# Down slabs of the second and later expert pairs loaded through ScalarE's DMA queue instead of SyncE's

## The chip, the cores and the metric

The kernel runs on one core of a Trainium2 chip. The metric is the device time of one execution in microseconds, the median over repeated executions. Nothing is shared with other cores.

## What is computed

A two-layer decoder trunk in float32 over one sequence of 256 tokens and width 1024. Layer 0 mixes with a Mamba-2 block, layer 1 with a dilated attention of 16 heads; each layer ends with a mixture of gated-MLP experts (4 groups of 8, two experts chosen for each token), and each part is followed by a layer norm. The part that matters here is the mixture, cut to its core:

```
hid = silu(t @ gate_w[g]) * (t @ up_w[g])           # per expert 1024 -> 512
out = out + (hid * gates[:, g]) @ down_w[g]         # per expert 512 -> 1024
```

gate_w, up_w and down_w of one expert are 1024 x 512, 1024 x 512 and 512 x 1024 floats: 2 MB each.

## The kernel before

The mixture works on items: an item is an expert with up to 64 of the tokens that chose it, and an expert with more tokens has several items. Items are done in pairs. A pair takes one half of TensorE's columns for each of its two items, so each weight matrix is streamed through TensorE once per item. The inputs of this case give 16 pairs in layer 0 and 13 in layer 1, 29 in all. The number is known only on the chip: the list of items and the count of further pairs are read from the tile `small` into registers, and each engine runs a loop of its own over the pairs.

A weight matrix is a slab of 128 partitions x 4096 floats (2 MB). Slabs live in `ring`, which has six slots; slab number j uses slot j modulo 6. A pair has six slabs, in this order: gate, gate, up, up, down, down. So each kind of slab always returns to the same two slots, and a slot is loaded again as soon as its slab of the pair before has been consumed. Two kinds of semaphore keep the order: `w_used` counts slabs that TensorE has consumed, and one `w_full` for each slot counts what has landed in it. SyncE does nothing but wait on `w_used` and issue loads, all on its own DMA queue.

TensorE's order in the loop over pairs (`expert_pair`, body for pair q): it turns the slot tables of pair q (lines 631 and 633), gathers the tokens of pair q+1 (L602), turns the hidden values (L639), then computes down of pair q (L662), gate of pair q+1 (L612), adds up the outputs of pair q (`combine`, L653 and L654), and computes up of pair q+1 (L612 again). So the slabs are consumed in the order down(q), gate(q+1), up(q+1), down(q+1). ScalarE evicts PSUM in two halves after down (L1073, one for each 512 columns), applies the silu after gate (L1058), and otherwise waits. VectorE works beside it.

After the loop of layer 0 SyncE loads the slabs of attention (kv_w, q_w, o_w), one for every two slots. Before both loops it loads the first pair's six slabs early, from a guess of the two likeliest experts.

Of the kernel before, what the change touches and what calls it, by code (L numbers as in the profile page):

```python
# [37 lines left out]
E = 32  # L38
# [5 lines left out]
RING = 6  # L44
# [10 lines left out]
J_MOE0 = J_OUT + 8  # L55
# [20 lines left out]
def program(nc, x, xT, consts, rows, in_w, out_w, kv_w, q_w, o_w, bias_pack, gate_w, up_w, down_w,  # L76
            ln_g, ln_b, out):
    ctx = ExitStack()
    with ctx:
        def sem(name):  # L80
            return ctx.enter_context(nc.semaphore(name))
# [118 lines left out]
        small = ctx.enter_context(nc.sbuf_tensor("small", [P, 2, NITEM + 1], mybir.dt.int32))  # L200
# [8 lines left out]
        w_full = [sem(f"w_full{i}") for i in range(RING)]  # L209
# [53 lines left out]
        def slab(w, i, k):  # L263
            return w[i].rearrange("p (k n) -> p k n", k=k)

        def wide(j):
            return ring[:, j % RING, :].rearrange("p (k n) -> p k n", k=KD)

        def tall(j):
            return ring[:, j % RING, :].rearrange("p (k n) -> p k n", k=4)  # L270
# [14 lines left out]
        def further_pairs(eng, L):  # L285

            return eng.value_load(small[0:1, L, NITEM:NITEM + 1], min_val=3, max_val=NITEM // 2 - 3)

        def first_two(eng, L):

            return [eng.value_load(first[0:1, L, i:i + 1], min_val=0, max_val=E - 1) for i in range(2)]
# [7 lines left out]
        @block.sync  # L299
        def _(sp):  # L300

            sp.dma_start(hT[:, :, :], xT).then_inc(x_in, 16)
            sp.dma_start(wide(0)[:, :, 0:P], slab(in_w, 0, KD)[:, :, 0:P]).then_inc(x_in, 16)

            def load(j, shape, src, pairs=None):
                if j >= RING:
                    n = j - RING + 1
                    sp.wait_ge(w_used, n if pairs is None else pairs * 6 + n)
                sp.dma_start(shape(j), src).then_inc(w_full[j % RING], 16)

            def load_pair(L, base, q, experts):

                for i, (w, shape) in enumerate(((gate_w, wide), (gate_w, wide), (up_w, wide), (up_w, wide),
                                                (down_w, tall), (down_w, tall))):
                    j = base + i
                    sp.wait_ge(w_used, q * 6 + (j - RING + 1))
                    k = 4 if shape is tall else KD
                    src = w[L, bass.ds(experts[i % 2], 1)].rearrange("e p (k n) -> p (e k) n", k=k)
                    sp.dma_start(shape(j), src).then_inc(w_full[j % RING], 16)

            def load_moe(L, base, before):

                sp.wait_ge(moe[L]["first"], L + 1)
                load_pair(L, base, before, first_two(sp, L))
                sp.wait_ge(moe[L]["route"], L + 1)
                further = further_pairs(sp, L)
                with sp.Fori(0, further) as p:
                    e = [sp.value_load(small[0:1, L, bass.ds(p * 2 + 2 + i, 1)], min_val=0, max_val=E - 1)
                         for i in range(2)]
                    load_pair(L, base, p + (before + 1), e)  # L330
                return further + (before + 1)

            for j, shape, src in pre:
                if j:
                    load(j, shape, src)
                else:
                    sp.dma_start(wide(0)[:, :, P:512], slab(in_w, 0, KD)[:, :, P:512]).then_inc(w_full[0], 16)
                    sp.dma_start(cst[:, :], consts).then_inc(c_in, 16)
            pairs0 = load_moe(0, J_MOE0, 0)
            for j, shape, src in mid:  # L340
                load(j, shape, src, pairs0)
            load_moe(1, J_MOE1, pairs0)
            for t in range(TB):
                sp.wait_ge(h_final[t], 1)
                sp.dma_start(out[0, t * P:(t + 1) * P, :], h[:, t, :]).then_inc(out_done, 16)
            sp.wait_ge(out_done, 16 * TB)
# [9 lines left out]
        def consumed(eng, base, q, before, n):  # L356

            eng.wait_ge(w_used, (q if before is None else before + q) * 6 + (base + n))
# [3 lines left out]
        def high_chunk(act, j, c, pairs=None):  # L362
            if c == 0:
                filled(act, j, pairs)
                n = j + 1 - RING + 1
                act.wait_ge(w_used, n if pairs is None else pairs * 6 + n)
            nc.scalar.activation(split_ring[:, (j + 1) % RING, c * CH:(c + 1) * CH],  # L367
                                 ring[:, j % RING, c * CH:(c + 1) * CH], ACT.Copy).then_inc(w_full[(j + 1) % RING], 4)
# [27 lines left out]
        def _(pe):  # L396
# [228 lines left out]
            def expert_pair(L, base, q, before, following):  # L625
# [19 lines left out]
                def combine(c):  # L645

                    if c == 0:
                        pe.wait_ge(m["selT"], q + 1)
                    pe.wait_ge(m["y_high"], q * 2 + (c + 1))
                    pe.wait_ge(m["y_low"], q * 2 + (c + 1))  # L650
                    cc = slice(c * 512, (c + 1) * 512)
                    for t, _, b in COMBINE[2 * c:2 * c + 2]:
                        mm(bank[b][:, :], selT[:, t * P:(t + 1) * P], y_high[:, cc], start=True, stop=False)  # L653
                        mm(bank[b][:, :], selT[:, t * P:(t + 1) * P], y_low[:, cc], start=False,  # L654
                           stop=True).then_inc(m["comb"], 1)
# [260 lines left out]
        def _(act):  # L916
# [133 lines left out]
            def copy_exT(m, n):  # L1050
                act.wait_ge(m["gathered"], n * 2 - 1)
                A(exT[:, 0:4, :], bank[0][:, :].rearrange("p (k c) -> p k c", k=4),
                  ACT.Copy).then_inc(m["exT_a"], 1)

            def expert_pair(m, base, q, before, following):
                consumed(act, base, q, before, 2)
                act.wait_ge(m["hid"], q + 1)
                A(silu_g[:, :], bank[2][:, :], ACT.Silu).then_inc(m["silu"], 1)  # L1058
                split_next = not following and base == J_MOE0
                act.wait_ge(m["slot_gate"], q + 1)  # L1060
                act.wait_ge(m["added"], q * 4 + 1)
                A(selT, bank[7][:, 0:S], ACT.Copy).then_inc(m["selT"], 1)  # L1062
                if following:
                    copy_exT(m, q + 2)
                for c in range(2):
                    if c == 1 and split_next:
                        for chunk in (0, 1):
                            high_chunk(act, J_ATT, chunk, q + 1)
                    if c == 0:
                        act.wait_ge(m["down_first"], q + 1)  # L1070
                    else:
                        consumed(act, base, q, before, 6)
                    A(y_high[:, c * 512:(c + 1) * 512], bank[5 + c][:, :], ACT.Copy,  # L1073
                      scale=slot_gate[:, 0:1]).then_inc(m["y_high"], 1)
                if split_next:
                    for chunk in (2, 3):
                        high_chunk(act, J_ATT, chunk, q + 1)

            def experts(L, base, before):
                m = moe[L]  # L1080
                act.wait_ge(m["gsub"], L + 1)
                ge = rt[:, 64:72]
                A(ge, ge, ACT.Exp).then_inc(m["gexp"], 1)
                act.wait_ge(m["dsub"], L + 1)
                A(rt[:, 72:74], rt[:, 72:74], ACT.Exp).then_inc(m["dexp"], 1)
                copy_exT(m, 1)
                act.wait_ge(m["turned"], L + 1)
                A(tablesT, bank[6][:, :], ACT.Copy).then_inc(m["turnedc"], 1)


                act.wait_ge(h_ready, L * 2 + 1)
                A(yacc[:, :, :], h[:, :, :], ACT.Copy, scale=ALPHA).then_inc(m["added"], 1)
                act.wait_ge(m["route"], L + 1)
                further = further_pairs(act, L)
                with act.Fori(0, further) as q:
                    expert_pair(m, base, q, before, True)
                expert_pair(m, base, further, before, False)
                return further + 1
# [632 lines left out]
```

## Time and profile before

| | |
|---|---|
| time, three executions | 1315.18 us median (1315.17, 1315.18, 1318.23) |
| profiled execution: its time, its span | 1318.15 us, 1316.2 us |
| mean granted TensorE clock | 0.977 of full speed |
| busy share of the span: PE, VectorE, ScalarE, GpSimd | 95%, 35%, 25%, 17% |
| moved by DMA | 422.09 MB, 414.04 MB of it through SyncE's queue (q1) |
| ScalarE's queue (q10) | 5.43 MB |
| loop over pairs, layer 0 | about 297 to 743 us |
| loop over pairs, layer 1 | about 943 to 1301 us |

The span is that of the profiled execution from its first to its last instruction; the execution's own time is 2 us longer. In the profile a matmul that waits for its operand counts as busy, so PE's 95% says little: idle time shows on the weight loads (PEld), which stand ahead of each matmul. "SPq" and "ACTq" are the instruction queues of SyncE and ScalarE, where DMA issues are recorded.

### The profile page before, as it was taken

What the parts mean: (1) busy time and instruction counts of PE and PEld (TensorE: products, weight loads), DVE (VectorE), ACT (ScalarE), POOL (GpSimd) and SP (SyncE); (2) the same over time, 40 slices, a digit from 0 to 9 for tenths busy, and PEclk for the clock granted to TensorE, in tenths of its full rate; (3) what the DMA queues carried; (4) which work ended last, traced back from release to release, by engine and by line L of the source; (5) the groups of instructions that cost most, each with busy time, mean ns of one, the idle gap of its engine ahead of it and who ended that gap; (6) DMA issues with size and microseconds to landing.
All of it is one profiled execution on the core that took longest, in us unless ns stands there. A gap on an engine that the chain in (4) does not pass through costs nothing.

```text
span 1316.2 us, 17104 instructions
## 1 busy us (share of the span) xinstructions
PE 1245.6 (95%) x6612; PEld 749.9 (57%) x6612; DVE 465.8 (35%) x978; ACT 329.6 (25%) x529; POOL 224.5 (17%) x114
## 2 busy tenths in 40 slices
PE   6898989999999999999999799998999999999995
PEld 5897777655444554554444387865544555444442
DVE  3754674532222222222222424454222222222224
ACT  4674446121111111111111345440111111111110
POOL 1364558210000000000000385413000000000000
PEclk9999999989999999999999899998999999999998
DMA  9431116929999999999999733056599999999993
GB/s 360 160 122 64 65 64 233 378 105 429 430 429 427 428 429 430 429 427 429 429 429 428 311 116 140 15 217 281 209 429 429 428 428 429 429 428 429 428 429 128
DMA packets 32948, 422.09 MB, mean 321 GB/s; under 512 B 3424, under 2 KB 5616, under 8 KB 7824
## 3 DMA queue, kind: packets, MB, share of 16 engines
q1 hardware_dynamic: 30736, 414.04, 75.3%
q10 hardware_dynamic: 1616, 5.43, 1.2%
q0 software_dynamic: 560, 2.12, 0.5%
q8 instruction: 24, 0.39, 0.1%
q14 instruction: 12, 0.10, 0.0%
HBM read 420.51 MB, written 1.07 MB: 320 GB/s over the span
## 4 chain that ended last, share of the span: by engine, by line
PE 77%; DVE 6%; POOL 4%; issue 4%; PEld 4%; ACT 2%; DMA 1%; PEldq 1%; ACTq 0%; DVEq 0%; SPq 0%; POOLq 0%
PE bank L612 33%; PE bank L662 16%; PE bank L602 8%; POOL split_ring L374 4%; PE bank L420 4%; PE bank L759 3%; PE bank L653 2%; PEld bank L547 2%; PE bank L654 2%; PE bank L757 2%; DVE arena L1276 1%; PEld bank L822 1%; PE bank L639 1%; DMA ring<-in_in_w 1%; PE bank L682 1%
## 5 line engine op out<-in xcount | busy, mean ns | idle before, releaser
L612 PE MATMUL bank<-ring,arena 128*64 128x512 f32 x1856 | 442.2, 595 | 0.0
L612 PEld LDWEIGHTS bank<-ring,arena 128*64 128x64 f32 x1856 | 169.3, 137 | 252.5 <-issue 222.9
L374 POOL TENSOR_TENSOR split_ring<-ring,split_ring 128x1024 fp32r<-128x1024 f32 x56 | 142.5, 2570 | 538.0 <-ACT split_ring L367 536.9
L662 PE MATMUL bank<-ring,arena 128*64 128x512 f32 x928 | 206.7, 596 | 1.7 <-DVE arena L1400 1.7
L1416 DVE TENSOR_TENSOR arena<-arena,bank 128x512 f32<-128x512 f32 x116 | 72.2, 681 | 182.4 <-PE bank L654 182.4
L662 PEld LDWEIGHTS bank<-ring,arena 128*64 128x64 f32 x928 | 65.0, 137 | 120.6 <-issue 117.0
L602 PE MATMUL bank<-arena 128*128 128x128 f32 x928 | 118.3, 282 | 2.8 <-DVE arena L1499 2.8
L602 PEld LDWEIGHTS bank<-arena 128*128 128x128 f32 x928 | 111.3, 197 | 2.9 <-issue 2.9
L1073 ACT ACTIVATE split_arena<-bank,arena 128x512 fp32r<-128x512 f32 x58 | 39.8, 687 | 231.0 <-PE bank L662 231.0
L1409 DVE SCALAR_TENSOR_TENSOR split_arena<-bank,arena,split_arena 128x512 fp32r<-128x512 f32 x58 | 43.5, 751 | 149.4 <-ACT split_arena L1073 149.4
L1396 DVE TENSOR_TENSOR arena<-arena,bank 128x512 f32<-128x512 f32 x29 | 20.0, 690 | 197.0 <-PE bank L612 197.0
L898 POOL TENSOR_TENSOR arena<-arena 128x1 f32<-128x1 f32 x8 | 5.9, 742 | 456.5 <-DVE arena L1318 456.5
L1058 ACT ACT_TABLE_LOAD x27 | 34.6, 1283 | 184.1 <-PE bank L612 184.1
L420 PE MATMUL bank<-split_arena 128*128 128x256 f32 x552 | 73.7, 292 | 3.7 <-DVE arena L1242 2.4
L420 PEld LDWEIGHTS bank<-split_arena 128*128 128x128 f32 x552 | 70.3, 198 | 5.2 <-DVE arena L1242 2.6
L1062 ACT ACTIVATE split_arena<-bank 128x256 fp32r<-128x256 f32 x29 | 11.1, 383 | 247.6 <-DVE arena L1398 247.6
L367 ACT ACTIVATE split_ring<-ring 128x1024 fp32r<-128x1024 f32 x64 | 63.4, 1048 | 12.5 <-issue 7.4
L759 PE MATMUL bank<-split_arena,split_ring 128*128 128x256 f32 x384 | 51.1, 292 | 5.6 <-DVE split_arena L1367 2.3
L759 PEld LDWEIGHTS bank<-split_arena,split_ring 128*128 128x128 f32 x384 | 48.7, 197 | 6.7 <-issue 2.9
L653 PE MATMUL bank<-split_arena 128*128 128x512 f32 x116 | 48.5, 418 | 3.4 <-DVE split_arena L1409 3.4
L495 PE MATMUL bank<-split_ring,split_arena 128*128 128x512 f32 x192 | 46.4, 400 | 2.9 <-issue 2.8
L547 PE MATMUL bank<-split_ring,split_arena 128*128 128x512 f32 x192 | 45.6, 395 | 1.4 <-DVE split_arena L1265 1.0
(259 smaller groups left out, 1217.4 us busy)
## 6 DMA issues: line engine op xcount, KB each, us to landing
ring<-in_gate_w SPq DMA_DIRECT2D x58, 2048.0 KB, 18.0
ring<-in_up_w SPq DMA_DIRECT2D x58, 2048.0 KB, 18.1
ring<-in_down_w SPq DMA_DIRECT2D x58, 2048.0 KB, 15.3
ring<-in_in_w SPq DMA_DIRECT2D x9, 2048.0 KB, 15.6
ring<-in_out_w SPq DMA_DIRECT2D x4, 2048.0 KB, 8.5
ring<-in_kv_w SPq DMA_DIRECT2D x4, 2048.0 KB, 8.7
ring<-in_q_w SPq DMA_DIRECT2D x2, 2048.0 KB, 10.7
ring<-in_o_w SPq DMA_DIRECT2D x2, 2048.0 KB, 8.1
```

What stands on the lines that cost most here:

```text
L367: nc.scalar.activation(split_ring[:, (j + 1) % RING, c * CH:(c + 1) * CH], ring[:, j % RING, c * CH:(c + 1) * CH], ACT.Copy).then_inc(w_fu ...
L374: unit.tensor_tensor(split_ring[:, j % RING, here], ring[:, j % RING, here], split_ring[:, (j + 1) % RING, here], ALU.subtract).then_inc(d ...
L420: last = mm(bank[i % 2][:, 0:S], w[:, k, :], a[:, k, :], start=n == 0 and k == 0, stop=n == 2 and k == KD - 1)
L495: mm(bank[2 + t][:, :], a[:, k, t * P:(t + 1) * P], w[:, k, :], start=k == 0 and n == 0, stop=k == KD - 1 and n == 2)
L547: mm(bank[4 + 2 * t + c][:, :], a[:, i, t * P:(t + 1) * P], w[:, i % 4, c * 512:(c + 1) * 512], start=i == 0 and n == 0, stop=i == 15 and ...
L602: last = mm(bank[half][:, k * P:(k + 1) * P], h[:, t, d:d + P], sel[:, t, :], start=t == 0, stop=t == TB - 1)
L612: last = mm(bank[out_bank][64 * e:64 * e + 64, :], exT[:, k, 64 * e:64 * e + 64], wide(base + first + e)[:, k, :], start=k == 0, stop=k == ...
L653: mm(bank[b][:, :], selT[:, t * P:(t + 1) * P], y_high[:, cc], start=True, stop=False)
L662: last = mm(bank[5 + c][64 * e:64 * e + 64, :], hidT[:, k, 64 * e:64 * e + 64], tall(base + 4 + e)[:, k, c * 512:(c + 1) * 512], start=k = ...
L759: last = mm(bank[u % 2][:, 0:S], w[:, k, (n % 4) * P:(n % 4 + 1) * P], a[:, k, :], **ends)
L1409: V.scalar_tensor_tensor(y_low[:, cc], bank[5 + c][:, :], slot_gate[:, 0:1], y_high[:, cc], ALU.mult, ALU.subtract).then_inc(m["y_low"], 1)
L1416: V.tensor_tensor(a, a, bank[b][:, :], ALU.add).then_inc(m["added"], 1)
```

## The change

The loads of the two down slabs of pair q+1 move from SyncE's program to ScalarE's. SyncE's loop keeps gate, gate, up, up; the first pair of each layer is still loaded whole by SyncE. ScalarE reads the two expert numbers of pair q+1 into registers at the head of its loop body, and issues both down loads on its own DMA queue at the end of the body, behind its second eviction (L1073 before, L1085 in the changed kernel). Destinations, sizes, semaphores and the values waited for stay as they are.

```
-            def load_pair(L, base, q, experts):
+            def load_pair(L, base, q, experts, n=4):
                 for i, (w, shape) in enumerate(((gate_w, wide), (gate_w, wide), (up_w, wide), (up_w, wide),
-                                                (down_w, tall), (down_w, tall))):
+                                                (down_w, tall), (down_w, tall))[:n]):
...
-                load_pair(L, base, before, first_two(sp, L))
+                load_pair(L, base, before, first_two(sp, L), 6)
...
+            def load_down(L, base, q, before, e):
+                for i in range(2):
+                    j = base + 4 + i
+                    consumed(act, base, q, before, 5 + i)
+                    act.dma_start(tall(j), down_w[L, bass.ds(e[i], 1)].rearrange("e p (k n) -> p (e k) n", k=4)
+                                  ).then_inc(w_full[j % RING], 16)
+
             def expert_pair(m, base, q, before, following):
+                if following:
+                    L = 0 if base == J_MOE0 else 1
+                    e = [act.value_load(small[0:1, L, bass.ds(q * 2 + 2 + i, 1)], min_val=0, max_val=E - 1)
+                         for i in range(2)]
...
                     A(y_high[:, c * 512:(c + 1) * 512], bank[5 + c][:, :], ACT.Copy,
                       scale=slot_gate[:, 0:1]).then_inc(m["y_high"], 1)
+                if following:
+                    load_down(L, base, q, before, e)
```

On SyncE, at the end of its loop body in layer 0 (L319 is the load, L316 the wait on `w_used`, L327 the loop's own instructions), the difference is:

```order
 L316 REGISTER_ALU
 L319 DMA ring<-in_up_w 128x4096
-L316 REGISTER_ALU
-L319 DMA ring<-in_down_w 128x4096
-L316 REGISTER_ALU
-L319 DMA ring<-in_down_w 128x4096
 L327 REGISTER_ALU
 L327 COMPARE_AND_BRANCH
```

The two down loads leave the loop body; after the up loads SyncE goes straight to the waits for the next pair's gate slots.

On ScalarE, at the end of its loop body in layer 0 (L1073 or L1085 is the eviction after down, L1060 the new load, L1095 or L1109 the loop's own instructions), the body before ends so:

```order
-L1073 ACTIVATE split_arena<-bank,arena 128x512
-L358 REGISTER_ALU
-L1073 ACTIVATE split_arena<-bank,arena 128x512
-L1095 REGISTER_ALU
-L1095 COMPARE_AND_BRANCH
```

and the changed one so:

```order
+L1085 ACTIVATE split_arena<-bank,arena 128x512
+L358 REGISTER_ALU
+L1085 ACTIVATE split_arena<-bank,arena 128x512
+L358 REGISTER_ALU
+L1060 ISA
+L1060 DMA ring<-in_down_w 128x4096
+L1060 ISA
+L1060 DMA ring<-in_down_w 128x4096
+L1109 REGISTER_ALU
+L1109 COMPARE_AND_BRANCH
```

Both loads stand behind the second eviction, and nothing else of ScalarE's moves. At the head of the same body (L1066 is the new read of the expert numbers, L1070 the silu) the changed kernel has ahead of the silu:

```order
+L1109 ISA
+L1066 TENSOR_LOAD small
+L1066 ISA x3
+L1066 TENSOR_LOAD small
+L1066 ISA x2
+L358 ISA
+L1069 REGISTER_ALU
+L1070 ACT_TABLE_LOAD
+L1070 ACTIVATE arena<-bank 128x512
```

Two reads and their checks are new ahead of the silu; the silu itself and its table load were there before.

## Rows read from the trace of the kernel before

**Rows 1.** Windows: granted clock, DMA share and GB/s are the last three columns.
```profile
core 0: us, PE busy (x) PEld busy (x) DVE busy (x) ACT busy (x) POOL busy (x), PEclk, DMA share, GB/s
300.00:410.00 110.00, 110.00 (x572) 51.73 (x572) 29.07 (x52) 16.56 (x23) 0.00 (x0) 1.00 1.01 429
410.00:720.00 310.00, 310.00 (x1552) 153.55 (x1553) 77.15 (x138) 44.72 (x64) 0.00 (x0) 1.00 1.01 429
1040.00:1270.00 230.00, 230.00 (x1150) 115.16 (x1148) 56.97 (x103) 32.52 (x46) 0.00 (x0) 1.00 1.01 428
```

**Rows 2.** Timeline of SyncE's queue: start us, length us; early and late pairs of layer 0.
```profile
337.21 0.84 SPq L319 DMA_DIRECT2D ring<-in_down_w  x2
364.96 0.84 SPq L319 DMA_DIRECT2D ring<-in_down_w  x2
...
685.36 0.84 SPq L319 DMA_DIRECT2D ring<-in_down_w  x2
692.39 1.17 SPq L319 DMA_DIRECT2D ring<-in_gate_w  x2
702.12 1.09 SPq L319 DMA_DIRECT2D ring<-in_up_w  x2
714.72 0.84 SPq L319 DMA_DIRECT2D ring<-in_down_w  x2
721.61 0.34 SPq L309 DMA_DIRECT2D ring<-in_kv_w  x1
731.51 0.34 SPq L309 DMA_DIRECT2D ring<-in_q_w  x1
```

**Rows 3.** Timeline of PE, an early pair of layer 0: start us, length us.
```profile
302.35 7.09 PE L662 MATMUL bank<-ring,arena 128*64 128x512 f32 x32
309.26 7.04 PE L612 MATMUL bank<-ring,arena 128*64 128x512 f32 x32
316.23 0.50 PE L653 MATMUL bank<-split_arena 128*128 128x512 f32 x1
...
318.26 7.09 PE L612 MATMUL bank<-ring,arena 128*64 128x512 f32 x32
325.27 0.44 PE L631 MATMUL bank<-arena 128*128 128x128 f32 x2
```

**Rows 4.** Waits over the whole span: us in total, times, longest.
```profile
PEld bank L612 <- DMA ring<-in_gate_w: 13.7, 20, 0.7
PEld bank L612 <- DMA ring<-in_up_w: 11.5, 21, 0.6
```

**Rows 5.** Timeline, all engines, around the last down load of layer 0.
```profile
714.76 0.69 ACT L1073 ACTIVATE split_arena<-bank,arena 128x512 fp32r<-128x512 f32 x1 [2.77 <-PE bank L662]
...
722.54 0.60 ACT L1058 ACTIVATE arena<-bank 128x512 f32<-128x512 f32 x1 [7.09 <-PE bank L612]
...
724.40 7.81 PE L612 MATMUL bank<-ring,arena 128*64 128x512 f32 x32
725.13 0.32 PEld L612 LDWEIGHTS bank<-ring,arena 128*64 128x64 f32 x4 [0.54 <-DMA ring<-in_up_w]
```

**Rows 6.** DMA issues, one window each: up at 643, down at 714, kv at 743.
```profile
ring<-in_up_w SPq DMA_DIRECT2D x2, 2048.0 KB, 20.1
...
ring<-in_down_w SPq DMA_DIRECT2D x2, 2048.0 KB, 17.5
...
ring<-in_kv_w SPq DMA_DIRECT2D x1, 2048.0 KB, 8.1
```

**Rows 7.** Timeline near 198 us: issues on both queues.
```profile
197.99 0.41 ACTq L1012 DMA_DIRECT2D arena<-in_x  x1
198.10 0.33 SPq L309 DMA_DIRECT2D ring<-in_out_w  x1
198.43 0.49 ACTq L925 DMA_DIRECT2D arena<-in_ln_g  x1
```

**Rows 8.** DMA view of 198 to 210 us: issues, KB each, us to landing.
```profile
DMA packets 670, 4.09 MB, mean 341 GB/s; under 512 B 55, under 2 KB 55, under 8 KB 542
...
q10 hardware_dynamic: 526, 1.99, 47.7%
q1 hardware_dynamic: 144, 2.10, 42.6%
...
ring<-in_out_w SPq DMA_DIRECT2D x1, 2048.0 KB, 9.6
arena<-in_x ACTq DMA_DIRECT2D x1, 1024.0 KB, 10.7
```

**Rows 9.** Windows: both queues active, then a pause of PE and what follows.
```profile
202.00:209.00 7.00, 5.99 (x37) 4.73 (x37) 4.03 (x8) 3.55 (x8) 7.00 (x4) 1.00 0.98 410
274.00:276.00 2.00, 0.62 (x20) 0.52 (x20) 1.21 (x8) 0.95 (x3) 0.00 (x0) 1.00 0.01 2
276.00:280.00 4.00, 4.00 (x22) 4.00 (x23) 2.10 (x15) 0.60 (x1) 0.00 (x0) 0.57 0.01 4
```

**Rows 10.** Source view of line 287, where engines read the pair count.
```profile
L287 ACTq TENSOR_LOAD <-small x2: 288/380/471, 284.5 to 930.2; - x2
```

## The prediction

> **What bounds the kernel now.** I read the windows first. From 300 to 720 us and from 1040 to 1270 us, inside the two loops over pairs, the DMA share is 1.01 and the rate 428 to 429 GB/s, and PE's clock is at full speed [rows 1]. DMA and PE both look full, so the question is which of them sets the pace. A pair is six slabs of 2.097 MB; at 429 GB/s a slab takes 4.89 us and a pair 29.3 us. The issues of SyncE tell the actual pace. Early in layer 0 the down issues are 27.75 us apart (337.21 to 364.96), late they are 29.36 us apart (685.36 to 714.72) [rows 2]. The early figure is PE's own pace: down 6.91 us (302.35 to 309.26), gate 6.97, the outputs' addition 2.03, up 7.01, and 4.83 for the tables, the gather and the turning; sum 27.75 [rows 3]. The late figure is the DMA's pace. PE starts each loop with six slabs landed, uses up that lead, and then waits for what lands: 20 waits of up to 0.7 us for gate and 21 of up to 0.6 us for up, 25 us in all [rows 4]. The six slots are always either being computed from or in the queue, and the queue is never empty.
>
> So the loops are bound by DMA with 1.6 us of PE slack in a pair, and what counts is not when a load is issued but which bytes the 16 DMA engines serve first.
>
> **Where the down slabs stand now.** I take the down issue at 714.72 as I = 0. PE starts up of that pair at 724.40 = I+9.7 and waits until the up slabs are there, about 725 = I+10.3 [rows 5]. The up slabs were issued 12.6 us before I with a median landing of 20.1 us; the second of a type lands half a slab and half an issue later, so I+10.2, the same. The down slabs land at a median of 17.5, the second one at about I+20.1 [rows 2, 6]. A slab that finds the queue empty lands after 8.1 us [rows 6], 3.2 more than its 4.89 of transfer; I split this into 1.6 before and 1.6 after the transfer; the split is my choice and drops out of the sums below, where only the whole 3.2 enters. The transfer of up thus ends at I+8.6, and that of down runs from there to I+18.4. In the one queue down stands behind up, which PE needs first: up 9.0 to 9.7 us after I, down about 20.9. This is the order of need.
>
> **What the change does to it.**
>
> 1. The issue. ScalarE's second eviction runs from 714.76 for 0.69 us [rows 5], so the down loads are issued 0.8 us later than now. Two issues take about 0.9 us on ScalarE (0.41 and 0.49 in [rows 7]), two reads of the expert numbers some 0.4 us each plus checks [rows 10], together about 2.5 us. ScalarE has nothing to do after its second eviction until the silu at 722.54, 7.1 us later, so they cost nothing. If that cover were gone, at most 2.5 us in a pair would be late for the silu, which itself is needed only after up, 7 us later. SyncE loses two issues in a pair, and it only waited: nothing there either.
>
> 2. The sharing. The down loads now come through another queue to the same 16 engines. How these divide themselves between two queues is shown once. At 197.99 ScalarE issued x (1 MB in 4 KB packets), at 198.10 SyncE issued one slab into an empty queue, and at 198.43 and later ScalarE two more 4 KB-packet loads [rows 7]. The slab landed after 9.6 us instead of 8.1, and x, issued first and half as large, landed only after 10.7 [rows 8]. Had x gone first as a whole, the slab would have waited 1 MB, 2.4 us or more. Had the slab gone first, it would not have lost anything. One 4 KB packet for each of its 144 packets of 16 KB is 0.59 MB, 1.4 us at 429 GB/s: the 1.5 measured. So the engines alternate packet by packet. All the weight packets are 16 KB, and two queues with slabs get half the rate each. The Trainium skill, page "DMA: Bandwidth & Descriptors", section "Queues, rings and completion order", says that each engine goes round robin between its queues at packet granularity; the rows agree.
>
> 3. The pair in which it would first be felt, with PE standing as it does now in the late pairs. Down's transfer can start at I+0.8+1.6 = I+2.4. Up has 8.6-2.4 = 6.2 us of transfer left and now gets half: it ends 12.4 us later and has landed at I+2.4+12.4+1.6 = I+16.4. PE would need it at I+9.0. That is a wait of 7.4 us instead of 0.6. Down, which nobody needs yet, has used the time.
>
> 4. It does not repeat. Bytes moved are the same and the engines stay full, so PE's wait puts PE later against the stream of slabs. If PE stands L us later than now, up has 6.2-L left when down joins, and lands at I+16.4-2L; that meets I+9.0 at L = 3.7. Down then: half rate for 5.0 us, alone from I+7.4 until the next gate load (issued at I+7.0, transfer from I+8.6), half rate again to its end, landed at I+2.4+19.6-1.2+1.6 = I+22.4. PE wants it at 9.0+7.0+4.83 = I+20.8, and waits 1.6 us, just the slack between 27.75 and 29.36. So with L = 3.7 the pace is again 29.36 us for a pair. The gate and up waits of [rows 4] turn into about 1.6 us before up or before down, and each loop ends L later, once.
>
> 5. The ends. In layer 0 kv and q follow, issued 6.9 and 16.8 us after I [rows 2]; they share with the last down slabs just as gate would have (kv from I+8.6 to 18.4, then q), so down still lands at I+22.4 and the 3.7 us are lost. In layer 1 nothing follows: the last down runs alone from I+7.4, lands at about I+16.3, and PE does not wait, 1.6 us won back, so 3.7-1.6 = 2.1. Nothing before, between or after the loops moves any slab.
>
> Sum: 3.7 + 2.1 = 5.8 us slower. The model is smooth where the chip has whole slabs, and the waits of neighbouring pairs may swing about this balance; at worst the whole first wait of 7.4 us stays in each loop, 14.8 us for both, and at best L is 0. I take 6 us, by the balance. Against the profiled execution's 1318.15 that is 1324; against the median of 1315.18 it is 1321, which I give.
>
> The unknown rate: with both queues at work the rows have 410 GB/s [rows 9], but with 4 KB packets among them. About 17 us of a pair would be shared. If 16 KB packets from two queues also ran at 410, a pair would take 17*(429/410-1) = 0.8 us more; over some 24 pairs (29 less the first two or three of each loop) that is 19 us. From above, a share of 1.01 leaves no gap to fill, and no row shows 16 KB packets faster; I bound a gain by 1%, 0.17 us in a pair, 4 us. I take no change, as packets are the same as now and the share says that the engines are never without a packet.
>
> **The rivals.**
>
> - *Nothing measurable (within 0.3%).* Bytes and pace are the same, and the shift L is smaller than worked out, because the lead is used up late and the queues take turns in favour of SyncE's backlog. For it: the loss comes once in a loop, and 5.8 us is close to the bound of 4. Against it: the alternation in [rows 8]. 1315 to 1319, centre 1317 (L near 1). The Trainium skill's same page, section "Issuing engines are not separate DMA queues", says that loads from several engines interleave on the same DMA engines and that this only saves issue time; taken alone it gives 1315.
>
> - *Much slower: the mixed rate or the clock.* Either 16 KB packets of two queues lose rate as above (19 us, 1340 with the sum), or PE's pauses become long enough for the clock. After a stretch in which PE was busy 0.62 of 2 us the granted clock was 0.57 for 4 us, between full speed and the lower level of 1.2 GHz [rows 9]. Waits of 0.7 us don't do this now [rows 1]; waits of 1.6 us, or 3 where pairs swing, might. One such fall costs 4*(1-0.57) = 1.7 us, of which the slack of 1.6 takes nearly all if it comes once in a pair; I put some 5 us more on it. 1326 to 1340, centre 1330.
>
> - *Faster.* One mechanism: the two queues together drive the DMA engines better than one. At L = 3.7 it must win back 5.8 us and 4 more to be seen, 10 us over 24 pairs, 0.4 us in a pair or 2.4% in the shared stretches: 439 GB/s, where no window of a loop shows more than 429. With a full share I see no room. 1309 (6 us below the median, half as much again as can be told).
>
> **How the numbers follow.** A measurement here can tell about 0.3%, 4 us, from no change. Forecast (1319 to 1326): 0.48. Nothing measurable: 0.28. Much slower: 0.17. Faster: 0.07. The range that leaves out no more than 2 in 10 is 1315 to 1332; that of the forecast alone is 1319 to 1326. Slower by over 0.3% is the forecast and the worse case, 0.65.
>
> **What would show it.** Down slabs on ACTq, issued 0.8 us after the end of down, with a median landing of about 16 to 19 us. Landing times of up that stretch in the pairs where the lead goes. PE's waits for gate gone, and waits of 1 to 2 us (a few up to 3) for up or down in their place, starting one or two pairs earlier than now. Late down issues still 29.36 us apart, DMA share still 1.01. Both loops longer, layer 0 by about 4 and layer 1 by about 2 us. A pace above 29.5 us in late pairs would prove the sum wrong by the mixed rate or the clock; waits for gate and up unchanged would prove the sharing wrong.

## The result

| | before | changed |
|---|---|---|
| median of executions | 1315.19 us (1315.17 to 1318.23, 4) | 1329.13 us (1327.96 to 1332.65, 4) |
| ratio, 95% interval | | 1.0105 [1.0081, 1.0129] |
| again, in the fifth experiment | 1318.97 us (1315.22 to 1325.49, 17) | 1329.08 us (1326.98 to 1335.17, 6) |
| ratio, 95% interval | | 1.0086 [1.0063, 1.0109] |
| profiled span | 1316.2 us | 1327.0 us |
| gate of the first pair to the end of layer 0's mixture | 466.5 us | 474.2 us |
| from there to gate of the first pair of layer 1 | 179.1 us | 180.5 us |
| gate of the first pair of layer 1 to VectorE's last instruction | 383.9 us | 385.7 us |

The change makes the kernel slower by about 1%. I forecast slower, by 6 us; it is 10 to 14. The last three lines are read from the timelines of the two profiled executions (first L612 of each layer, first L590 after layer 0's loop). Layer 0's loop costs 7.6 us and layer 1's 1.8 us, 9.4 of the 10.8 us between the spans.

The windows of the changed kernel inside the loops:

```profile
core 0: us, PE busy (x) PEld busy (x) DVE busy (x) ACT busy (x) POOL busy (x), PEclk, DMA share, GB/s
...
410.00:720.00 310.00, 304.94 (x1556) 139.43 (x1552) 77.55 (x139) 44.73 (x64) 0.00 (x0) 1.00 1.01 428
1040.00:1270.00 230.00, 225.67 (x1140) 101.17 (x1140) 57.51 (x102) 33.52 (x47) 0.00 (x0) 1.00 1.01 428
```

Against [rows 1] nothing has moved in the last three columns: full clock, full DMA share, 428 GB/s. The chip moves the same bytes at the same rate. What has moved is whom PE waits for. The waits of the changed kernel on slabs (us in total, times, longest):

```profile
PEld bank L662 <- DMA ring<-in_down_w: 33.5, 24, 3.9
PE bank L662 <- DMA ring<-in_down_w: 13.4, 20, 3.0
...
PEld bank L612 <- DMA ring<-in_up_w: 3.2, 3, 1.2
```

The 41 waits for gate and up of [rows 4] are gone but for three, and down (L662) waits in 24 of 29 pairs. The chain that ended last follows them, by engine and by line (from the page):

```profile
PE 46%; DMA 37%; DVE 6%; issue 3%; POOL 3%; ACT 2%; PEld 1%; ACTq 1%; PEldq 0%; SPq 0%; DVEq 0%; POOLq 0%
DMA ring<-in_down_w 32%; PE bank L662 15%; PE bank L612 8%; PE bank L420 4%; PE bank L759 3%; PE bank L547 3%; DMA ring<-in_up_w 3%; POOL split_ring L374 3%; PE bank L602 3%; PE bank L757 2%; DVE arena L1290 1%; PEld bank L822 1%; DMA ring<-in_in_w 1%; PE bank L682 1%; ACTq L1060 1%
```

It now runs through the down loads for a third of the span. The timeline of ScalarE, with the eviction ahead of the first down issue, then the first down issues and the last ones of layer 0:

```profile
309.40 0.69 ACT L1085 ACTIVATE split_arena<-bank,arena 128x512 fp32r<-128x512 f32 x1 [2.77 <-PE bank L662]
309.61 0.87 ACTq L1060 DMA_DIRECT2D ring<-in_down_w  x2
337.36 0.85 ACTq L1060 DMA_DIRECT2D ring<-in_down_w  x2
365.90 0.85 ACTq L1060 DMA_DIRECT2D ring<-in_down_w  x2
396.47 0.85 ACTq L1060 DMA_DIRECT2D ring<-in_down_w  x2
...
689.59 0.85 ACTq L1060 DMA_DIRECT2D ring<-in_down_w  x2
718.95 0.85 ACTq L1060 DMA_DIRECT2D ring<-in_down_w  x2
```

Late issues are 29.36 us apart, to the last digit the pace of before. The distance grows after one step of 27.75 us (28.54, then 30.57), where before there were three such steps. The last issue is 4.2 us later than its fellow in [rows 2]. So the loss inside the loop is one shift of about 4 us and not a slower pace. The rest of layer 0 shows at its last pair, in the timeline of PE (PEld is its weight load; the releaser stands in brackets):

```profile
727.53 7.10 PE L612 MATMUL bank<-ring,arena 128*64 128x512 f32 x32
734.56 0.44 PE L631 MATMUL bank<-arena 128*128 128x128 f32 x2
...
735.43 0.66 PE L639 MATMUL bank<-arena 128*128 128x128 f32 x4
741.06 0.29 PEld L662 LDWEIGHTS bank<-ring,arena 128*64 128x64 f32 x4 [3.92 <-DMA ring<-in_down_w]
741.06 6.74 PE L662 MATMUL bank<-ring,arena 128*64 128x512 f32 x22 [3.04 <-DMA ring<-in_down_w]
...
747.74 0.49 PE L653 MATMUL bank<-split_arena 128*128 128x512 f32 x1
```

Down waits 3.9 us there for its second slab, which lands 22 us after its issue at 718.95. Before, the same wait was 0.2 us:

```profile
734.51 5.78 PE L662 MATMUL bank<-ring,arena 128*64 128x512 f32 x24 [0.86 <-DVE arena L1400]
734.92 0.20 PEld L662 LDWEIGHTS bank<-ring,arena 128*64 128x64 f32 x3 [0.23 <-DMA ring<-in_down_w]
...
740.23 0.49 PE L653 MATMUL bank<-split_arena 128*128 128x512 f32 x1
```

The wait is not all that this pair loses. Here are the windows of the changed kernel in the wait, behind it and further on:

```profile
738.00:741.00 3.00, 0.02 (x1) 0.00 (x0) 0.00 (x0) 0.00 (x0) 0.00 (x0) 0.91 1.00 418
741.00:743.50 2.50, 2.44 (x6) 0.77 (x8) 0.00 (x0) 0.00 (x0) 0.00 (x0) 0.50 0.80 334
743.50:750.00 6.50, 6.50 (x28) 2.37 (x26) 2.22 (x4) 2.58 (x3) 2.17 (x1) 0.97 0.01 4
```

After 3 us in which PE had nothing to do, down goes on at a granted clock of 0.50, the lower level of 1.2 GHz; before, the clock was 1.00 over the whole of the last down (734.51 to 743.27). From down's first matmul (736.95) to the addition behind its first half (747.74) PE takes 10.8 us, where it took 5.7 before (734.51 to 740.23). The longer wait accounts for 3.7 of these 5.1 us, and the remaining 1.4 fit the clock.

How the engines divide themselves shows in the DMA view of 7 us in a late pair (610 to 617 us), while the down slabs and the next gate slabs are both in their queues:

```profile
DMA packets 202, 3.05 MB, mean 435 GB/s; under 512 B 16, under 2 KB 16, under 8 KB 16
...
q10 hardware_dynamic: 115, 1.62, 54.5%
q1 hardware_dynamic: 87, 1.43, 47.8%
```

ScalarE's queue (q10) and SyncE's (q1) get nearly the same share of the engines, and together no less than one queue alone. The landing times in the traces show the sharing where the lead goes: of the up loads issued at 353 us the second lands after 22.6 us, where before it landed after 19.6.

### The profile page after: what moved, and what is told of

Its sections match the earlier page's. It is cut to its first block, busy times and chain, and to the rows that moved or that the text cites. A ratio compares the mean times of both kernels' runs of the same rounds, so it can differ in the third digit from the quotient of the medians.

```text
span 1327.0 us, 17350 instructions
## 1 busy us (share of the span) xinstructions
PE 1242.5 (94%) x6612; PEld 718.5 (54%) x6612; DVE 465.2 (35%) x978; ACT 329.5 (25%) x530; POOL 224.6 (17%) x114
## 4 chain that ended last, share of the span: by engine, by line
PE 46%; DMA 37%; DVE 6%; issue 3%; POOL 3%; ACT 2%; PEld 1%; ACTq 1%; PEldq 0%; SPq 0%; DVEq 0%; POOLq 0%
DMA ring<-in_down_w 32%; PE bank L662 15%; PE bank L612 8%; PE bank L420 4%; PE bank L759 3%; PE bank L547 3%; DMA ring<-in_up_w 3%; POOL split_ring L374 3%; PE bank L602 3%; PE bank L757 2%; DVE arena L1290 1%; PEld bank L822 1%; DMA ring<-in_in_w 1%; PE bank L682 1%; ACTq L1060 1%
## 5 line engine op out<-in xcount | busy, mean ns | idle before, releaser
L612 PE MATMUL bank<-ring,arena 128*64 128x512 f32 x1856 | 431.4, 594 | 0.6 <-DMA ring<-in_up_w 0.4
L612 PEld LDWEIGHTS bank<-ring,arena 128*64 128x64 f32 x1856 | 137.9, 137 | 260.7 <-issue 257.4
L662 PE MATMUL bank<-ring,arena 128*64 128x512 f32 x928 | 231.9, 600 | 15.1 <-DMA ring<-in_down_w 13.4
L662 PEld LDWEIGHTS bank<-ring,arena 128*64 128x64 f32 x928 | 69.2, 138 | 154.8 <-issue 118.1
L602 PE MATMUL bank<-arena 128*128 128x128 f32 x928 | 119.4, 284 | 2.8 <-DVE arena L1513 2.8
L602 PEld LDWEIGHTS bank<-arena 128*128 128x128 f32 x928 | 112.4, 198 | 2.9 <-issue 2.9
L1085 ACT ACTIVATE split_arena<-bank,arena 128x512 fp32r<-128x512 f32 x58 | 39.9, 687 | 269.7 <-PE bank L662 269.7
```

What stands on the lines that cost most here:

```text
L602: last = mm(bank[half][:, k * P:(k + 1) * P], h[:, t, d:d + P], sel[:, t, :], start=t == 0, stop=t == TB - 1)
L612: last = mm(bank[out_bank][64 * e:64 * e + 64, :], exT[:, k, 64 * e:64 * e + 64], wide(base + first + e)[:, k, :], start=k == 0, stop=k == ...
L662: last = mm(bank[5 + c][64 * e:64 * e + 64, :], hidT[:, k, 64 * e:64 * e + 64], tall(base + 4 + e)[:, k, c * 512:(c + 1) * 512], start=k = ...
```

## The experiments

The ratios are to the kernel before, executed on the same chip in the same session. The stages named are those of the table above.

**1. All but the queue.** SyncE keeps the down loads, but waits for ScalarE's second eviction; ScalarE reads the expert numbers.

```
                    if shape is tall and evicted is not None:
                        sp.wait_ge(moe[L]["y_high"], evicted)         # p * 2 + 2
                    else:
                        sp.wait_ge(w_used, q * 6 + (j - RING + 1))
...
                    for i in range(2):                                 # ScalarE, head of its body
                        act.value_load(small[0:1, L, bass.ds(q * 2 + 2 + i, 1)], min_val=0, max_val=E - 1)
```

> The kernel before with all of the change but the queue: SyncE issues the down slabs only after ScalarE's second eviction (0.8 us later), and ScalarE reads the two expert numbers at the head of its body. If sharing between two queues is the cause, nothing changes: time as before within 2 us, late down issues 29.36 us apart, waits for gate and up as before. If the later issue or the reads on ScalarE are the cause, it keeps most of the 14 us of the changed kernel.

Measured: 1.0015 [1.0000, 1.0029]. The loops are 466.8 and 383.6 us, as before, and the waits too:

```profile
PEld bank L615 <- DMA ring<-in_gate_w: 13.9, 21, 0.7
PEld bank L615 <- DMA ring<-in_up_w: 11.7, 21, 0.6
```

The stretch between the loops, which this edit does not touch, was 180.6 us here and 179.1 in the profile of before. Neither the later issue nor the reads cost anything in the loops. What costs is that the loads stand in another queue.

**2. All slabs through ScalarE's queue.** ScalarE issues gate behind its wait for gate and up behind its wait for up, down as in the change; SyncE's loop is gone.

```
            def load_wide(L, base, q, before, e, w, first):
                for i in range(2):
                    j = base + first + i
                    consumed(act, base, q, before, first + 1 + i)
                    act.dma_start(wide(j), w[L, bass.ds(e[i], 1)].rearrange("e p (k n) -> p (e k) n", k=KD)
                                  ).then_inc(w_full[j % RING], 16)
```

> All slabs of the second and later pairs come through ScalarE's queue, in their old order; SyncE loads only the first pair and, behind the loop of layer 0, the attention slabs. Sharing: no queue competes inside a loop, so both loops keep their pace and waits as before, layer 1 costs 0; but at the end of layer 0 kv and q on SyncE's queue share with the last down slabs (kv from 8.6, q from 18.4 us after the down issue), whose landing goes from 20 to about 29 us: +9 us in layer 0, about +9 in all. Work on ScalarE or its queue as such as the cause: both loops longer, layer 1 by 2 us or more, as six issues now stand there instead of two.

Measured: 1.0095 [1.0075, 1.0116]. Layer 1 is 383.6 us, no loss, with six issues in a pair on ScalarE. Layer 0 is 479.1, 12.6 us more, and one place holds nearly all of it, the last down (weight loads and matmuls of down, layer 0's last pair):

```profile
738.17 0.19 PEld L658 LDWEIGHTS bank<-ring,arena 128*64 128x64 f32 x2 [1.50 <-DMA ring<-in_down_w]
...
747.34 0.30 PEld L658 LDWEIGHTS bank<-ring,arena 128*64 128x64 f32 x4 [8.98 <-DMA ring<-in_down_w]
```

The last down waits 10.5 us where the kernel before waited 0.2; its second slab lands 29.1 us after its issue, where about 29 was expected. kv and q, issued later on the other queue, take half the rate from slabs that are needed at once. The 9 us expected are there. Behind the pause PE's granted clock was 0.50 from 747 to 753 us, and down's pairs of matmuls started 0.85 us apart instead of 0.43. That adds up to 2.9 us and fits the rest, but was not tried apart.

**3. kv and q held.** The changed kernel; SyncE issues kv only when up of the last pair is consumed.

```
-                    sp.wait_ge(w_used, n if pairs is None else pairs * 6 + n)
+                    sp.wait_ge(w_used, n if pairs is None else pairs * 6 + n + later)
...
-                load(j, shape, src, pairs0)
+                load(j, shape, src, pairs0, 3 if j == J_ATT else 0)
```

> The changed kernel, but SyncE holds the first attention slab (kv) and q behind it until the last pair's up slabs are consumed. Sharing, with the last pair needing its down slabs 2.4 us earlier than others as no gather stands ahead: the last down slabs run alone, land before they are needed, and the 3.9 us wait ahead of the last down goes; loop of layer 0 longer than before by 2.5 us instead of 7.5, layer 1 unchanged at +2.2, in all 5 us less than the changed kernel, about +6 to +9 on before. If the 7.5 us of layer 0 come from the pairs inside the loop: no gain on the changed kernel.

Measured: 1.0046 [1.0031, 1.0061]. Layer 0 is 469.8 us, 3.3 over before instead of 7.6; layer 1 is 385.7, as in the changed kernel. The last down does not wait for its slabs (a wait of 0.9 us for VectorE was there before too):

```profile
735.24 0.34 SPq L309 DMA_DIRECT2D ring<-in_kv_w  x1
...
737.51 5.37 PE L662 MATMUL bank<-ring,arena 128*64 128x512 f32 x24 [0.86 <-DVE arena L1414]
```

PE's clock is 1.00 over this down too (737 to 747 us). So 4.3 of layer 0's 7.6 us were made by kv and q behind the loop, through the wait and the lower clock behind it, and 3.3 by the pairs.

**4. One slab of each kind on each queue.** Both queues work all the time, but what shares is needed together.

```
-                                                (down_w, tall), (down_w, tall))[:n]):
+                                                (down_w, tall), (down_w, tall))):
+                    if i % step:                       # step = 2: SyncE keeps the first item's slabs
+                        continue
...
+            def load_second(L, base, q, before, e, w, shape, k, n):      # ScalarE: gate 1, up 3, down 5
+                j = base + n
+                consumed(act, base, q, before, n + 1)
+                act.dma_start(shape(j), w[L, bass.ds(e, 1)].rearrange("e p (k n) -> p (e k) n", k=k)
+                              ).then_inc(w_full[j % RING], 16)
```

> Each kind of slab is divided: the first item's slab comes through SyncE's queue, the second item's through ScalarE's. The two queues share all the time, but the two slabs that share are needed together. If order of need is what costs: the pairs land as before, less than 1 us in each loop, in all +0 to +1.5 us. If two active queues lose rate, or issues on ScalarE cost: slower than the changed kernel's +14, with a pace above 29.4 us in late pairs or a rate under 428 GB/s.

Measured: 0.9997 [0.9980, 1.0015]. The loops are 467.3 and 383.7 us. The DMA view of 500 to 700 us and the window of 410 to 720:

```profile
q10 hardware_dynamic: 2940, 42.93, 50.4%
q1 hardware_dynamic: 2931, 42.78, 50.3%
```
```profile
410.00:720.00 310.00, 310.00 (x1549) 152.21 (x1549) 77.10 (x137) 44.34 (x63) 0.00 (x0) 1.00 1.01 428
```

Two queues at half the rate each move 428 GB/s together and cost nothing, if the slabs that share are wanted at the same time. That removes "two queues lose rate" as a cause. What is left is the order in which slabs of different urgency land.

**5. The changed kernel again.** No edit.

> The changed kernel again, beside more executions of the kernel before. Its two loops are 7.6 and 1.8 us longer in the profile, 9.4 us in all; the stretch between the loops moved by 1.4 us with the clock's falls. If that is all, the ratio is about 1.007 (+9 us), and the +14 us of the first measurement were partly the narrow spread of its few executions. If something outside the loops adds to it steadily, it is again +14.

Measured: 1.0086 [1.0063, 1.0109], and loops of 475.9 and 386.1 us, 11.6 us together over before. The executions of before spread from 1315.22 to 1325.49 us here; its four first ones lay at the lower end. The difference of 14 us was partly that; a steady loss outside the loops isn't needed. Layer 0 is 1.8 us longer than in the first profile of the same kernel. Of that, 1.1 us lie in the last down, where the clock was still 0.50 over 741 to 745 us, while in the first profile it was back at 1.00 by about 744.

**6. Down held back by 7 us.** The changed kernel; ScalarE issues down only when the next pair's gate is consumed.

```
-                    consumed(act, base, q, before, 5 + i)
+                    consumed(act, base, q, before, 8)
```

> The changed kernel, but ScalarE holds the down loads until gate of the next pair is consumed, 7 us more than now. Sharing: down now competes with the next pair's gate slabs on SyncE's queue all the way and lands 30 us after the end of the down before it where 21 would do, so every pair waits about 8 to 9 us for down, the pace goes to about 37 us, both loops together some 220 us longer (1530 us), with the DMA share well under 1. If a later issue only shifts the stream once, as it did at 0.8 us: less than 20 us on the changed kernel.

Measured: 1628.18 us, 1.2345 [1.2310, 1.2380]. A wait for down comes in every pair behind the first, and the pace in late pairs is 40.9 us (waits in us, times, longest; then two issues, one pair apart):

```profile
PEld bank L662 <- DMA ring<-in_down_w: 288.9, 51, 9.6
PE bank L662 <- DMA ring<-in_down_w: 259.7, 51, 8.7
```
```profile
642.39 1.17 SPq L319 DMA_DIRECT2D ring<-in_gate_w  x2
...
683.31 1.17 SPq L319 DMA_DIRECT2D ring<-in_gate_w  x2
```

The direction is as expected and the size was too small, 220 us against 309: the pace was to be 37 us. One missing step is the clock. In one pair of it, first the pause for the second down slab, then what follows:

```profile
658.00:668.00 10.00, 1.07 (x2) 0.19 (x2) 0.76 (x2) 0.00 (x0) 0.00 (x0) 0.69 1.01 431
668.00:672.00 4.00, 3.93 (x10) 1.25 (x12) 0.00 (x0) 0.00 (x0) 0.00 (x0) 0.50 1.01 430
```

PE is idle for 8.9 of these 10 us, the granted clock goes to 0.50, and down computes at 1.2 GHz; by the distances of its matmuls that costs 2.0 us in this pair. The other 1.9 of the 3.9 us are the landing: the second down slab lands 31.8 us after the end of the down before it (636.19 to 668.03), not 30. In the changed kernel the waits of 0.6 to 1.4 us inside the loops leave the clock at 1.00.

**7. Gate through ScalarE's queue** instead of down.

```
+            def load_gate(L, base, q, before, e):
+                for i in range(2):
+                    j = base + i
+                    consumed(act, base, q, before, 1 + i)
+                    act.dma_start(wide(j), gate_w[L, bass.ds(e[i], 1)].rearrange("e p (k n) -> p (e k) n", k=KD)
...
                 consumed(act, base, q, before, 2)
+                if following:
+                    load_gate(L, base, q, before, e)
```

> The gate slabs come through ScalarE's queue and up and down through SyncE's. Sharing between slabs of different urgency: any kind does, so a one-off loss again: waits move to gate, pace 29.36 us, layer 0 about +4 and layer 1 about +4 us on before, +8 in all (worked out by stepping the two queues at half rate each through the pairs). If the loss is due to the down slabs or to the place behind the eviction: as before.

Measured: 1.0059 [1.0038, 1.0080]. Layer 0 is 470.6 us (+4.1), layer 1 is 387.1 (+3.2), with the waits now on gate:

```profile
PEld bank L614 <- DMA ring<-in_gate_w: 34.7, 23, 2.8
PE bank L614 <- DMA ring<-in_gate_w: 15.2, 12, 2.0
```

Nothing is special about down or its place behind the eviction: gate in a queue of its own costs a one-off shift of 3 to 4 us in a loop as well. Up was not tried. In layer 1 one wait for gate of 2.8 us is followed by a granted clock of 0.50 (1050.5 to 1053.5 us), so part of the 3.2 us may be the clock's.

**8. An earlier start of the stream.** The kernel before, in one queue. In each layer the second pair's gate and down slabs are reloaded in halves, the first half when TensorE has consumed that half of the first pair's slab.

```
            def load_in_halves(L, base, q, w, shape, k, first, used, landed, experts):
                src = [w[L, bass.ds(e, 1)].rearrange("e p (k n) -> p (e k) n", k=k) for e in experts]
                sp.wait_ge(moe[L][used], 1)
                for i in range(2):
                    sp.dma_start(shape(base + first + i)[:, 0:k // 2, :], src[i][:, 0:k // 2, :]
                                 ).then_inc(moe[L][landed], 16)
                for i in range(2):
                    j = base + first + i
                    sp.wait_ge(w_used, q * 6 + (j - RING + 1))
                    sp.dma_start(shape(j)[:, k // 2:k, :], src[i][:, k // 2:k, :]).then_inc(w_full[j % RING], 16)
```

> The kernel before, one queue, with the stream of each loop started earlier: the second pair's gate and down slabs are reloaded in two halves each, the first half as soon as TensorE has consumed that half. The loops end when the stream of slabs ends, so what starts it earlier ends it earlier: the gate halves leave 3.4 us earlier, the down halves 1.7 us; the stream gains 2.6 us in each loop, 5 us in all (ratio about 0.996). If PE's own work sets the end, or the extra loads cost as much: no change.

Measured: 0.9973 [0.9958, 0.9988], about 3.6 us faster than before, and 1.1% faster than the changed kernel. The loops are 465.1 us (-1.4) and 381.6 (-2.3), together 3.7 where 5.2 was expected. The issues of the halves (L328 first, L333 second half) in layer 0:

```profile
287.33 0.85 SPq L328 DMA_DIRECT2D ring<-in_gate_w  x2
290.74 0.85 SPq L333 DMA_DIRECT2D ring<-in_gate_w  x2
297.47 0.81 SPq L321 DMA_DIRECT2D ring<-in_up_w  x2
307.61 0.81 SPq L328 DMA_DIRECT2D ring<-in_down_w  x2
309.31 1.56 SPq L333 DMA_DIRECT2D ring<-in_down_w  x2
```

Gate leaves 3.4 us earlier and down 1.7 us, as planned. Not all of that reaches the end of the stream. Counted from the loop's first gate, the second pair's last down slab lands 1.6 us earlier than before in layer 0 and 2.3 us earlier in layer 1, and the loops keep about that. Why layer 0 gains less isn't settled.

## Why the prediction was right, and where it fell short

**The number.** The difference is 14 us by the first medians and 10 by those of the fifth experiment, where 6 were forecast. The measured 1329.1 us is 8 us above the 1321 given and above the forecast's own 1319 to 1326. It lies within the stated 1315 to 1332, and in the interval that I had set aside for the rival "much slower". The direction and the mechanism inside the loops were right; that the range held owes something to its width.

**The bound** (27.75 us of PE against 29.36 of DMA in a pair): right. Late issues are 29.36 us apart in both kernels, at 428 GB/s.

**Step 1, the issue costs nothing:** right, by experiment 1. Its 0.8 us was too much. The issue at 309.61 starts 0.2 us after the second eviction has started (309.40 in the same trace), not behind its end.

**Step 2, half the rate each:** right, by the shares of 54.5% and 47.8% and by experiments 2 and 4. One reading was off: the 144 packets of [rows 8] are 128 of 16 KB, which make the slab's 2.10 MB, and 16 tiny ones. One 4 KB packet for each of the 128 gives 1.2 us where 1.5 was measured. The rule of the Trainium skill (page "DMA: Bandwidth & Descriptors", section "Queues, rings and completion order"), that an engine goes round its queues packet by packet, agrees with these shares. The same page's section "Issuing engines are not separate DMA queues" says that issuing from several engines saves only the time it takes to issue. The runs agree that nothing is gained, and show besides that something can be lost (10 to 14 us here).

**Steps 3 and 4, one shift L of 3.7 us, then the old pace:** right. The last down issue of layer 0 is 4.2 us later than before, the pairs cost 3.3 us in layer 0 by experiment 3, and the wait that takes up the slack stands as 1.4 us on down's weight loads, where 1.6 was worked out (0.5 us of the same wait shows on the matmuls).

**Step 5, layer 1, 2.1 us:** right. Measured 1.8 and, in experiment 5, 2.2.

**Step 5, layer 0, "down still lands at I+22.4 and the 3.7 us are lost":** this step failed. The landing was right, 22.1 us after the issue. What I took for the time at which PE wants the last down, I+20.8, was wrong: the last pair has no gather for a next pair (L602), so from up to down it takes 2.4 us instead of 4.83, and down is wanted at I+18.4. The rows were there, up's end at 732.1 and down's start at 734.5 in the trace of before. The wait became 3.9 us instead of 1.6, and the clock fell behind it, for 1.4 us more. Layer 0 cost 7.6 us instead of 3.7. Experiment 3 removed 4.3 us of it by taking kv and q away from behind the loop.

**The sum** was 5.8 us and the loops measured 9.4 in the profile and 11.6 in the second one. Of the 3.6 us between 5.8 and 9.4, about 2.4 are the last pair's missing gather and 1.4 its lower clock, less the 0.3 by which layer 1 was overrated. What the first measurement has beyond the loops, 4.5 us, is within the spread of executions: before gave 1315.2 to 1325.5 us in later sessions, and the stretch between the loops took 177.7 to 180.9 us in the profiles.

**The rivals.** Nothing measurable: false. Lost rate: false, 435 GB/s while both queues work. The clock: it stayed at 1.00 under the waits of 0.6 to 1.4 us, as the sum had it, but not under the last one of layer 0, where PE stood for 3 us; that cost about 1.4 us. I had put such falls (1.7 us each) into this rival only and at nothing in the sum. Experiment 6 shows them in every pair. Faster: false.

## What to carry to other kernels

Where DMA sets the pace, a queue of loads is an order of landing, and of the orders tried in whole slabs the order of need was the best, in one queue or divided evenly between two. Moving the less urgent loads to a second queue doesn't put them beside the urgent ones but gives them half of the engines' time; if loads of unlike urgency must sit in two queues, divide them so that what shares is wanted together. To predict such a change, work out for each load when it lands and when it is wanted, and do the first and last turns of the loop by themselves, since they lack work that the others have. A wait can also cost more than its length, when the clock falls behind it. And when the loads set the end, look at what starts their stream: reloading half a slab early made the kernel before 3.6 us faster.

## What the runs showed that I had not expected

- A DMA issue on ScalarE doesn't wait for the end of the activation ahead of it: it stands 0.21 us behind the activation's start (309.40, 309.61), and the activation takes 0.69 us.
- Holding the down loads back by 7 us in a second queue cost 309 us (23%), a loss in every pair and not once, and the DMA share in 410 to 720 us fell to 0.74. Before, down landed at about I+20.1 and was wanted at I+20.8, so its slack was under 1 us. How much of the loss is the delay and how much the sharing was not tried apart. An estimate from the rows: two gate and two down slabs need 4 x 4.89 + 3.2 = 22.8 us from gate's issue in one queue as well, and the second down slab landed 25.6 us after it (642.39 to 668.03), so by this estimate most of it is the delay.
- Executions of one kernel, before, spread over 10 us in a session of 17, more than the 3 us that the first four suggested.
